# Down products two blocks behind, a reordered ending, and 22 warm-up products of 64 columns in a decoder layer

### What is the reference?

```python
h2 = rmsnorm(x, g_ffn)                                   # after mLSTM, pooling, w_out
a  = einsum('btd,df->btf', h2, w_gate)                   # 1024 -> 2816
bu = einsum('btd,df->btf', h2, w_up)
x  = x + einsum('btf,fd->btd', silu(a) * bu, w_down)     # 2816 -> 1024
y  = x * rsqrt(mean(x * x) + eps) * g_final              # y_prompt and y_sample
```

### What does the change do?

It does five things. The warm-up is 22 products of 64 columns instead of 11 of 128. `down(f)` runs behind the gate/up products of block f+2 instead of f+1. In the loop VectorE makes the sample's part before it splits the low part of `hid`. The whole reduction of the sample's transposed sum is VectorE's (32 columns), TensorE's 8 fold products go, and the sample's residual product comes behind the last `down`. In the ending VectorE copies the sample's result out of PSUM, squares and sums it; ScalarE scales the first half of y ahead of the sample's square root; and the first half is stored first.

```diff
-        WARM_UP = 11
+        WARM_UP = 22
-                pe.matmul(ps[:, 7, 0:P], ones[:], ones[:], start=True, stop=True)
+                pe.matmul(ps[:, 7, 0:P // 2], ones[:], ones[:, 0:P // 2], start=True, stop=True)
@@ TensorE, feed-forward part
-                if f == DOWN_FIRST:
-                    down(0)
-                if f >= DOWN_FIRST and f < FT - 1:
-                    down(f - 1)
+                if f >= DOWN_BEHIND:                    # DOWN_BEHIND = 2
+                    down(f - DOWN_BEHIND)
             pe.wait_ge(hid_done, FT - 2)
             residual()
-            down(FT - 2)
+            for f in range(FT - DOWN_BEHIND, FT):
+                down(f)
             pe.wait_ge(*at("s_placed"))
             sample_sum(0)
-            down(FT - 1)
-            pe.wait_ge(*at("s_turned"))
-            for t in range(BY_VECTOR, Q):               # BY_VECTOR = 24, Q = 32
-                pe.matmul(ps[0:Q, S_BANK, 0:Q], fold, s_turned[:, :, t], start=False, stop=False)
             pe.wait_ge(*at("s_folded"))
             sample_sum(1).then_inc(ev["s_reduced"], 1)
@@ VectorE
-                if f == FT - 1:
-                    sample_part(f)
+                for i in SAMPLE_IN.get(f, (f,)):
+                    sample_part(i)
                 dve.wait_ge(hid_high, f + 1)
...
-                if f < FT - 1:
-                    for i in SAMPLE_IN.get(f, (f,)):
-                        sample_part(i)
...
-            dve.tensor_reduce(s_sums[:, 1, :], s_turned[:, :, 0:BY_VECTOR], AX.X, ALU.add).then_inc(ev["s_folded"], 1)
+            dve.tensor_reduce(s_sums[:, 1, :], s_turned[:], AX.X, ALU.add).then_inc(ev["s_folded"], 1)
...
+            dve.wait_ge(*at("s_reduced"))
+            dve.tensor_copy(s_out[:, 0, :], ps[0:Q, S_BANK, 0:Q]).then_inc(ev["s_y_copied"], 1)
             dve.wait_ge(*at("y_std"))
             dve.reciprocal(y_part[:, 4:5], y_part[:, 3:4]).then_inc(ev["y_rstd"], 1)
+            dve.wait_ge(*at("s_y_copied"))
+            dve.tensor_tensor(s_out[:, 1, :], s_out[:, 0, :], s_out[:, 0, :], ALU.mult).then_inc(ev["s_y_sq"], 1)
+            dve.wait_ge(*at("s_y_sq"))
+            dve.tensor_reduce(s_part[0:Q, 0:1], s_out[:, 1, :], AX.X, ALU.add).then_inc(ev["s_y_sum"], 1)
@@ ScalarE
-            act.wait_ge(*at("s_reduced"))
-            act.activation(s_out[:, 0, :], ps[0:Q, S_BANK, 0:Q], ACT.Square, accum_out=s_part[0:Q, 0:1]).then_inc(ev["s_y_sum"], 1)
+            act.wait_ge(*at("y_gained"))
+            act.wait_ge(*at("y_rstd"))
+            act.activation(y_tok[:, 0:W], y_tok[:, 0:W], ACT.Copy, scale=y_part[:, 4:5]).then_inc(ev["y_first"], 1)
             act.wait_ge(*at("s_y_ssq"))
             act.activation(s_part[0:Q, 1:2], ps[0:Q, S_SSQ_BANK, 0:1], ACT.Sqrt, ...).then_inc(ev["s_y_std"], 1)
-            act.wait_ge(*at("y_gained"))
-            act.wait_ge(*at("y_rstd"))
-            act.activation(y_tok[:, 0:W], y_tok[:, 0:W], ACT.Copy, scale=y_part[:, 4:5]).then_inc(ev["y_first"], 1)
@@ SyncE
+            sp.wait_ge(*at("y_first"))
+            store(y_d[:, 0:W], y_tok[:, 0:W])
             sp.wait_ge(*at("y_second"))
             store(y_d[:, W:], y_tok[:, W:])
-            sp.wait_ge(*at("y_first"))
-            store(y_d[:, 0:W], y_tok[:, 0:W])
```

More of the change, by code:

```diff
@@ L96 @@
     "act_heads": "k_by_tok s_v_hi w_exp h_squared",
-    "act_roots": "norm_loaded ffn_std sig_loaded roots_loaded y_squared*2 y_std s_y_sum s_y_std y_first",
+    "act_roots": "norm_loaded ffn_std sig_loaded roots_loaded y_squared*2 y_std y_first s_y_std",
     "dve_norm": "wg_scaled own_ssq wg_lo*2 own_rstd own_xn own_hn hist_rstd hist_coef std_out",
@@ L105 @@
     "dve_decode": "s_den_neg s_den_max s_den_inv h_scaled s_h s_sq o_gated state_after s_mean chunk_mixed s_hn s_mixed",
-    "dve_mix": "ffn_rstd x_normed s_placed s_turned s_folded y_mean y_gained y_rstd y_second s_y_rstd s_y_out",
+    "dve_mix": "ffn_rstd x_normed s_placed s_turned s_folded y_mean y_gained s_y_copied y_rstd s_y_sq s_y_sum y_second s_y_rstd s_y_out",
     "pe_gates": "own_ssq_sum gates_done prefix_done e_turned m_spread",
@@ L434, in trunk_program @@
         RAW_FROM = 3
-        DOWN_FIRST = 2
-        BY_VECTOR = 24
+        DOWN_BEHIND = 2
         SAMPLE_IN = {0: (), 1: (), 2: (0,), 3: (1,), 4: (2,), 5: (3, 4), 6: (5,), 7: (6, 7)}
@@ L1234, in _ @@
             dve.wait_ge(*at("s_y_rstd"))
-            dve.scalar_tensor_tensor(out=s_out[:, 1, :], in0=ps[0:Q, S_BANK, 0:Q], scalar=s_part[0:Q, 2:3], in1=rows("g_final", 0, Q),
+            dve.scalar_tensor_tensor(out=s_out[:, 1, :], in0=s_out[:, 0, :], scalar=s_part[0:Q, 2:3], in1=rows("g_final", 0, Q),
                                      op0=ALU.mult, op1=ALU.mult).then_inc(ev["s_y_out"], 1)
```

### What does the profiler show before the change?

One profiled execution on the slowest core, in us unless ns is written; L12 is line 12 of the kernel. 1 busy time (PEld: TensorE's weight loads), 2 busy tenths in 40 slices (PEclk: granted clock), 3 DMA queues, 4 the chain that ended last, 5 costly groups with the idle time before them and its releaser, 6 DMA issues.

```text
span 268.1 us, 5491 instructions; the slowest of 8 cores (267.5 to 268.1 us)
## 1 busy us (share of the span) xinstructions
PE 261.2 (97%) x1911; PEld 244.2 (91%) x1911; DVE 146.1 (54%) x271; ACT 91.0 (34%) x179; POOL 39.8 (15%) x52
## 2 busy tenths in 40 slices
PE   7999999999999999999999999999999999999993
PEld 6789999999999879999999999999999999999982
DVE  1434626992340447052852176766775766767584
ACT  4655346431232211000324464233224233232334
POOL 4461033740000024303311200000000000000000
PEclk9999999999999999999999999999999999999999
DMA  6999348800597008999999997499999999995002
GB/s 147 292 296 324 148 158 222 251 0 0 127 268 285 26 4 177 237 312 324 320 342 343 302 314 249 134 286 312 331 326 341 338 336 317 312 320 186 1 2 79
DMA packets 18243, 60.92 MB, mean 227 GB/s; under 512 B 2340, under 2 KB 3112, under 8 KB 18216
## 3 DMA queue, kind: packets, MB, share of 16 engines
q1 hardware_dynamic: 17728, 59.64, 70.8%
q10 hardware_dynamic: 488, 0.93, 1.5%
HBM read 59.44 MB, written 1.12 MB: 226 GB/s over the span
## 4 chain that ended last, share of the span: by engine, by line
PE 93%; DMA 3%; ACT 1%; SPq 1%; issue 1%; DVE 0%; DVEq 0%; ACTq 0%
PE ps L1244 38%; PE ps L1361 21%; PE ps L1537 11%; PE ps L1326 10%; PE ps L1501 5%; DMA xh_raw<-x_first 3%; PE ps L1429 2%; PE ps L1338 1%; ACT xn2n L805 0%; PE ps L1253 0%; PE ps L1490 0%; PE ps L1448 0%; PE ps L1456 0%; PE ps L1436 0%; PE ps L1447 0%
## 5 line engine op out<-in xcount | busy, mean ns | idle before, releaser
L1244 PEld LDWEIGHTS ps<-xn2n,more 128*128 128x128 f32 x368 | 43.0, 191 | 1.0
L1244 PE MATMUL ps<-xn2n,more 128*128 128x129 f32 x368 | 43.0, 274 | 0.0
L1361 PE MATMUL ps<-kv_hi,xh_mov 128*128 128x260 f32 (+1 forms) x192 | 35.4, 320 | 0.0
L1361 PEld LDWEIGHTS ps<-kv_hi,xh_mov 128*128 128x128 f32 x192 | 29.6, 189 | 2.7
L1244 PEld LDWEIGHTS ps<-xn2n,first 128*128 128x128 f32 x240 | 28.0, 191 | 0.6
L1244 PE MATMUL ps<-xn2n,first 128*128 128x129 f32 x240 | 28.1, 274 | 0.0
L798 ACT ACTIVATE hid_hi<-hid 128x128 fp32r<-128x128 f32 x22 | 6.9, 312 | 54.7 <-DVE hid L1197 47.3
L1326 PE MATMUL ps<-kv_hi,xh_mov 128*128 128x260 f32 (+1 forms) x128 | 24.5, 327 | 0.5 <-ACT kv_hi L636 0.5
L1326 PEld LDWEIGHTS ps<-kv_hi,xh_mov 128*128 128x128 f32 x128 | 19.2, 188 | 3.3 <-issue 1.4
L827 DVE SCALAR_TENSOR_TENSOR kv_lo<-first,kv_hi 128x1032 fp32r<-128x1032 f32 (+2 forms) x11 | 11.0, 1017 | 18.0 <-ACT kv_hi L636 10.0
L1361 PE MATMUL ps<-kv_lo,xh_mov 128*128 128x260 f32 (+1 forms) x96 | 20.3, 320 | 0.0
(11 more groups left out here) (285 smaller groups left out, 418.8 us busy)
## 6 DMA issues: line engine op xcount, KB each, us to landing
more<-w_gu SPq DMA_DIRECT2D x24, 512.0 KB, 13.9
first<-w_gu SPq DMA_DIRECT2D x20, 512.0 KB, 13.2
more<-w_down SPq DMA_DIRECT2D x12, 512.0 KB, 14.3
first<-w_down SPq DMA_DIRECT2D x10, 512.0 KB, 14.0
first<-w_quo SPq DMA_DIRECT2D x8, 512.0 KB, 11.3
first<-w_kv SPq DMA_DIRECT2D x7, 516.0 KB, 11.5
more<-w_out SPq DMA_DIRECT2D x7, 512.0 KB, 9.5
xh_raw<-x_hist SPq DMA_DIRECT2D x4, 512.0 KB, 7.3
```

The source lines that it names most:

```text
L1244: ins = pe.matmul(out, w[:, i, :], mov(k), start=begin and i == 0, stop=end and i == len(ks) - 1)
L1361: ins = pe.matmul(out, tokens(j, x, k), c(w[:, k]), start=first and head, stop=last and w is kv_lo)
```

### What were the times without the change?

| what | before |
|---|---|
| device time, median of 3 runs | 269.54 us |
| device time of the profiled execution | 269.62 us |
| its span on the slowest core (all: 267.5 to 268.1) | 268.1 us |
| TensorE busy, passes | 261.2 us (97%), 1911 |
| VectorE busy | 146.1 us (54%) |
| ScalarE busy | 91.0 us (34%) |
| share of TensorE in the chain that ended last | 93% |
| mean granted TensorE clock of the eight cores | 0.994 to 1.000 |

### What was expected?

TensorE was taken to bound the kernel almost everywhere, with 93% of the chain. From 269.54 us, the start's +0.4 and the ending's -0.1 gave 269.84, said as 269.9 us, range 269.1 to 270.7.

### What happened to the run time?

Slower: a run takes 1.8% more time than it did.

| what | before | after |
|---|---|---|
| device time, median | 269.47 us (269.33 to 269.80) | 274.50 us (274.34 to 274.80) |
| device time of the profiled execution | 269.62 us | 274.80 us |
| its span on the slowest core (all cores) | 268.1 us (267.5 to 268.1) | 273.3 us (271.7 to 273.3) |
| TensorE busy, passes | 261.2 us, 1911 | 266.3 us, 1917 |
| VectorE busy | 146.1 us | 146.1 us |

The changed kernel is slower: the ratio is 1.0183, with a 95% interval of 1.0171 to 1.0196, that is 5.0 us. Each median here is of four executions.

A forecast was written before the change was run, and what follows sets the result against it.

The forecast's parts named there:

- Two blocks behind costs nothing: The 22 blocks: running `down` one block later only reorders TensorE's passes, nobody waited for the split parts, so they give nothing.
- A pass costs its 128 weight columns, not the 64 it streams: Warm-up: a pass hardly depends on what it streams, 0.099 us with one column against 0.118 with 129.
- The rival that 64-column passes cost half: Warm-up ends no later, both stores come 0.4 us earlier: 269.1 us; chance of faster by over 0.2% was 0.13.
- If the slow rate again lasts to about 5.3 us: Warm-up: 19 passes fit in the slow rate, 25 more at 0.1 us end at 7.8 instead of 5.8 us.
- The opening then runs at full rate: Start, behind the warm-up: not stated, only implied by adding 4.1 us of opening products to 7.8 us.
- The sum's 4.1 us of opening products: Start: TensorE's opening products before 11.80 us; 7.8 + 4.1 + 0.2 gives 12.1 to 12.2 us.
- The waits of the opening take up 1.6 of 2 us: Start: TensorE waited for operands before 11.80 us, so only 0.4 of the 2 us come through, 0.2 to 0.8 over cores.
- The ending gives 0.1 us: Ending: -0.1 us, from -0.3 to +0.1; last large store from 265.2 to 264.9, second half of y and sample's store later.

### Why was the prediction wrong?

The main cause of the measured outcome is the warm-up: 22 products of 64 columns, that is 44 passes, kept TensorE busy from 1.45 to 11.06 us without its rate ever rising, and this alone makes the kernel 1.0186 times as long (275.09 us), where the whole change makes it 1.0183 times (274.50 against 269.47 us). With the warm-up put back and all else changed the kernel took 269.95 us beside 269.98 before. The step that failed is the carried moment at which TensorE's rate rises: the prediction let it rise at 5.3 us, and with 64 columns it rose at 13.0 us at the earliest, behind the warm-up.

The prediction was 269.9 us, at most 270.7. Step by step:

- **Two blocks behind costs nothing: held.** 18 blocks of the feed-forward part took 89.27 us against 89.26.
- **A pass costs its 128 weight columns, not the 64 it streams: held.** It was read from 1-column passes at 0.099 us beside 129-column ones at 0.118. In the warm-up the median pass took 421 ns at either width, and its weight load 333 ns. So halving the width saved nothing, and doubling the number doubled the passes. The rival that 64-column passes cost half is out with it.
- **"If the slow rate again lasts to about 5.3 us", 25 passes of 0.1 us follow and the warm-up ends at 7.8 us: this failed.** It carried over the moment at which the rate rose, though the change halved the columns of every product. All 44 passes kept the slow pace, 0.219 us each, and the warm-up ended at 11.06. With 22 products of 128 columns, the same number of instructions, it took 6.80 to 8.05 us on seven cores. Even at 128 columns 5.3 us is one core's moment and not the kernel's: in the kernel before the rate rose between 4.9 and 7.2 us, by core, and with 22 products of 128 columns between 4.5 and 7.5, so that the warm-up then ended at 8.24 to 9.50 us on those seven and not at 7.8.
- **The opening then runs at full rate: this failed too, unsaid.** The sum's 4.1 us of opening products presumes it. The opening began slow, at 0.43 us for 512 columns, and quickened only at 13.0 to 15.8 us, some 2 to 5 us behind the end of the warm-up; the later on a core, the longer its span, from 271.7 to 273.3 us.
- **The waits of the opening take up 1.6 of 2 us: right in kind, and 1.9 in size.** At full rate and without a wait the 192 opening passes take 31.10 us, as measured with 22 products of 128 columns. Before, on the slowest core, the end of the opening lay 39.01 - 5.97 = 33.04 us behind the end of the warm-up, so 1.9 us were waits and gaps.
- **The ending gives 0.1 us: right in size by the traces, in part by luck, and not shown by the times.** Counted from the end of the opening, the second half of y starts 0.17 us earlier, where 0.1 later was forecast; the sample's store is issued 0.10 earlier, where 0.1 later was forecast; and the large stores are issued 0.56 earlier, where 0.3 was forecast. With the whole change except the warm-up the ratio is 1.0004, between 0.9989 and 1.0020.

The sum, corrected, on the slowest cores: the warm-up ends 11.06 - 5.97 = 5.09 us later; the waits of 1.94 us go; the slow passes at the head of the opening, which took 33.35 us, add 33.35 - 31.10 = 2.25. That is 5.4 us at its end, and 5.2 in the span with the ending's 0.2 taken off. The split between the last two terms rests on the 31.10 us of the run with 22 products of 128 columns; their sum does not.

The two faults feed each other, as far as the traces explain it. Width alone (11 products of 64 columns) cost 0.34% (271.07 us), number alone (22 of 128) 0.45% (271.35), but both together 1.86%: at the slow rate each of the added passes costs double, and what the opening's waits could still take up of 2 us, they could not of 5.

The Trainium skill, "TensorE: Matmul & The Clock Gate", section "What's actually happening", says of the clock that "the default state is throttled, and activity releases the throttle". The traces agree that TensorE begins slow. But in the changed kernel it was busy for 9.62 us without a gap, by the profile, and stayed slow. The same page of the Trainium skill, section "Wait — 56ns, not 53.3ns?", gives 426.7 ns between 512-column matmuls at 1.2 GHz and 215.7 at 2.4. The traces agree with 0.43 us, and have 0.23 us at the quick rate, some 7% more.

What stays open: with the old warm-up put back, one core idled 1.80 us before its first operands, lost the clock and spanned 270.3 us; a core also spanned 269.5 us in one of ten further executions, and none over 269.1 in 19 of the kernel before, which is too little to tell whether that comes more often with the rest of the change than without it. No width but 64 and 128 was tried as warm-up, and why products of 64 columns do not raise the rate is not shown.

### What carries over to other kernels?

A warm-up that ends before the data arrive delays nothing as long as TensorE does not idle too long behind it (after 1.80 us of idling one core here fell to half its clock), and one that ends after them is paid in full once the waits are used up, so set its length by the first operand and not by a count. Splitting its products into twice as many of half the width leaves the weight loads, and here it took away the one thing a warm-up is for: judge it by where on each core the quick passes begin, in the warm-up, right behind it or long after. An "if" in a prediction that carries a rate across the very change being made deserves a rival with its own price.

### What did the runs show of the hardware?

Products of 64 columns kept TensorE busy for 9.6 us and did not bring it to its full rate on any of 8 cores; products of 128 columns did so within 44 passes on every core. At 64 columns the passes took 0.219 us all along, and the passes behind them began slow too: the pace doubled 2 to 5 us behind the 44 passes of 64 columns and 3 to 6 us behind 22 of them, on all 8 cores, but within 1 us behind 22 passes of 128 columns on the cores where it had not doubled before.

The column of the granted clock can hide this. For the changed kernel's start it reads 1.00 throughout, though the 512-column passes from 11 us on came 0.43 us apart, and 0.23 us apart in the kernel before. The columns are the stretch and its width, busy us and number of TensorE, its weight loads, VectorE, ScalarE and GpSimd, then the granted clock, the DMA share and GB/s:

```profile
6.00:11.00 5.00, 5.00 (x25) 5.00 (x25) 1.38 (x3) 2.36 (x5) 2.11 (x5) 1.00 0.94 278
11.00:12.00 1.00, 1.00 (x4) 0.81 (x4) 1.00 (x2) 0.74 (x2) 0.12 (x1) 1.00 0.85 291
```

In the run with the old warm-up put back, one core idled 1.80 us behind it, and there the column did show the fall, from 1.00 to 0.50 (1.2 GHz), at the same pace of 0.43 us for 512 columns:

```profile
10.00:11.00 1.00, 1.00 (x4) 0.79 (x3) 0.82 (x1) 0.23 (x1) 1.00 (x2) 0.50 0.94 297
```

So the same pace stands once beside 1.00 (11.00 to 12.00 above) and once beside 0.50. The trace shows why: on this core of the changed kernel its first entry for the clock stands at 15.79 us, where the spacing of 260-column passes falls from 0.22 to 0.12 us, and a stretch without an entry is shown as 1.00. So in these traces the spacing of passes is the evidence at the start.
